# A two-layer decoder trunk on one core: projection banks are evacuated by ScalarE, and evacuations are planned by half steps

**Trace summary.** One profiled execution on the slowest core, in us unless ns is written; L12 is line 12 of the kernel. 1 busy time (PEld: TensorE's weight loads), 2 busy tenths in 40 slices (PEclk: granted clock), 3 DMA queues, 4 the chain that ended last, 5 costly groups with the idle time before them and its releaser, 6 DMA issues. The chain is left out here.

```text
span 1744.2 us, 21412 instructions
## 1 busy us (share of the span) xinstructions
PE 1610.4 (92%) x7536; PEld 956.3 (55%) x7536; DVE 546.2 (31%) x1700; ACT 594.5 (34%) x1561; POOL 499.7 (29%) x484
## 2 busy tenths in 40 slices
PE   6995888889999999999998997999999999999898
PEld 5662354545555555554444475756656657666343
DVE  3405444343312222221222211125344444444121
ACT  4202343334423333331111012235545546455100
POOL 0001242433423232230000200137546556556000
PEclk9996999999999999999999999999999999999999
DMA  7501201000040202005110440300010010000521
GB/s 233 123 0 60 58 1 22 10 13 1 1 121 13 49 1 49 1 18 175 52 52 30 105 143 25 97 14 24 2 36 15 1 37 14 1 1 1 157 72 73
DMA packets 114467, 82.97 MB, mean 48 GB/s; under 512 B 55425, under 2 KB 103681, under 8 KB 113953
## 3 DMA queue, kind: packets, MB, share of 16 engines
q1 hardware_dynamic: 111936, 71.28, 14.8%
q0 software_dynamic: 2400, 10.11, 1.9%
HBM read 68.27 MB, written 11.01 MB: 45 GB/s over the span
## 5 line engine op out<-in xcount | busy, mean ns | idle before, releaser
L682 PE MATMUL PS<-hT,w_slots 128*128 128x512 f32 x864 | 426.8, 595 | 14.0 <-DVE oT L689 6.2
L909 POOL TENSOR_SCALAR work_odd<-work_odd 128x64 f32<-128x64 f32 (+8 forms) x224 | 261.5, 1182 | 212.0 <-DVE work_odd L963 180.2
L909 POOL TENSOR_SCALAR work<-work 128x256 f32<-128x256 f32 (+7 forms) x160 | 196.2, 1227 | 387.4 <-DVE work L960 387.4
L682 PEld LDWEIGHTS PS<-hT,w_slots 128*128 128x128 f32 x864 | 147.5, 190 | 79.4 <-issue 73.3
L871 ACT ACTIVATE work_odd<-PS,work_odd 128x64 f32<-128x64 f32 (+8 forms) x224 | 124.1, 557 | 183.6 <-DVE work_odd L942 160.5
L942 DVE CUSTOM_DVE_ANT_0 PS<-PS,work_odd 128x64 f32<-128x64 f32 (+4 forms) x192 | 105.4, 559 | 246.7 <-PE PS L818 215.2
L871 ACT ACTIVATE work<-PS,work 128x257 f32<-128x257 f32 (+9 forms) x160 | 92.3, 577 | 223.0 <-DVE work L951 129.7
L1052 PE MATMUL PS<-work,oT 128*128 128x512 f32 x384 | 166.0, 592 | 0.7 <-PEq L749 0.7
L818 PE MATMUL PS<-keys,queries 128*128 128x512 f32 (+4 forms) x512 | 133.1, 382 | 0.0
L164 PE MATMUL PS<-hT,w_slots 128*128 128x512 f32 x288 | 126.2, 600 | 3.9 <-PEq L1784 3.0
L1052 PEld LDWEIGHTS PS<-work,oT 128*128 128x128 f32 x384 | 72.4, 190 | 89.4 <-issue 89.4
(11 more groups left out here) (225 smaller groups left out, 1942.9 us busy)
## 6 DMA issues: line engine op xcount, KB each, us to landing
w_slots<-w_mem_kv SPq DMA_DIRECT2D x16, 512.0 KB, 4.2
w_slots<-w_in_odd SPq DMA_DIRECT2D x13, 512.0 KB, 3.9
work<-x SPq DMA_DIRECT2D x8, 512.0 KB, 8.4
w_slots<-w_in_even SPq DMA_DIRECT2D x8, 512.0 KB, 4.2
w_slots<-w_in_even SPq DMA_DIRECT2D x16, 256.0 KB, 3.8
work<-w_out_even SPq DMA_DIRECT2D x8, 512.0 KB, 6.5
work_odd<-x SPq DMA_DIRECT2D x8, 512.0 KB, 4.5
x_scratch<-work_odd SPq DMA_DIRECT2D x8, 512.0 KB, 2.9
```

What stands on the lines that cost most here:

```text
L682: return nc.tensor.matmul(PS[:, bank, :], w[:, m, :], hT[:, m, cut], start=m == 0, stop=m == KT - 1)
L909: ins = nc.gpsimd.tensor_scalar(cut, cut, coef[:, p["col"]:p["col"] + 1], None, ALU.mult)
```

**Starting point.**

| quantity | value |
|---|---|
| median of 3 runs (lowest, highest) | 1745.56 us (1745.16, 1747.0) |
| the profiled execution's own time | 1746.35 us |
| its span in the trace | 1744.2 us |
| busy: TensorE, ScalarE, VectorE, GpSimd | 92%, 34%, 31%, 29% |
| mla, 178 to 484 us: TensorE busy of 306.00 | 273.62 us |
| swa, 484 to 780 us: TensorE busy of 296.00 | 291.52 us |
| nsa, 1130 to 1620 us: TensorE busy of 490.00 | 467.31 us |

**Reference program.**

```python
def even_layer(h, mem_n, pos, table, w_in, ...):
    (c_q, c_kv, k_rope, g_mla, q_swa, k_swa, v_swa, g_swa, q_mem, g_mem) = split_cols(h @ w_in, EVEN_SPLITS)
    o_mla = mla_attention(c_q, c_kv, k_rope, pos, ...) * jax.nn.silu(g_mla)      # 8 heads, causal
    o_swa = banded_attention(q_swa, k_swa, v_swa, pos, table, 128, sinks) * jax.nn.silu(g_swa)
    o_mem = memory_attention(q_mem, mem_n, w_mem_kv) * jax.nn.silu(g_mem)        # 4 heads, 256 memory tokens
    return jnp.concatenate([o_mla, o_swa, o_mem], axis=-1) @ w_out

def odd_layer(h, mem_n, pos, table, w_in, ...):
    (q, k_cmp, v_cmp, k_slc, v_slc, k_win, v_win, g_logit, g_nsa, q_mem, g_mem) = split_cols(h @ w_in, ODD_SPLITS)
    ...                                   # o_nsa: compressed, selected and window branches, mixed by sigmoid(g_logit)
    o_nsa = o_nsa * jax.nn.silu(g_nsa)
    o_mem = memory_attention(q_mem, mem_n, w_mem_kv) * jax.nn.silu(g_mem)
    return jnp.concatenate([o_nsa, o_mem], axis=-1) @ w_out
```

**Modification.** A gate's evacuation used to be tanh(g/2) on ScalarE and then a product on VectorE that read the bank. Now ScalarE does tanh, and a copy of g/2 into the output tile; VectorE multiplies the two in SBUF, and the closing product of a block drops its factor of 0.5. The plan keeps time in modelled microseconds: a bank is held to be free `lag` after its job's last matmul (1.0; 1.6 for gates and keys; 3.0 for queries that VectorE also works on), where it used to be whole or half steps. Evacuations are listed by half steps: a job that ends in half h is evacuated in half h+1 (a second part in h+3), where it used to be the beginning of the next step on ScalarE and the end of the next step on VectorE. VectorE's evacuations of an even half stand ahead of its closing products, those of an odd half behind them. The lines in which TensorE waits for a bank are as they were: for ScalarE's part, and for VectorE's where the job has one.

```diff
--- before.py
+++ after.py
@@ -462,7 +462,7 @@
 
     TP, OB, RING = (4, 6), 5, 32
     QB_ORDER = ((3, 0, 2, 1), (7, 4, 6, 5))
-    WIDE_US, TILE_US, PAIR_US, BURST_US = 0.866, 0.109, 0.117, 0.3
+    WIDE_US, TILE_US, PAIR_US, BURST_US, LAG_US = 0.866, 0.109, 0.117, 0.3, 1.0
 
     ln = lambda kind, qb: dict(mla=P * (qb + 1), slc=P * (qb + 1), win=P * min(qb + 1, 5), swa=P * min(qb + 1, 2),
                                mem=MEM, cmp=NC + 1)[kind]
@@ -555,13 +555,14 @@
             b["step"] = b["units"][-1] + look + 1
             b["before"] = sum(o["units"][-1] < b["units"][0] for o in outs if o is not b)
         steps = len(units) + look + 3
-        cost = [0.0] * steps
+        cost, scores = [0.0] * steps, [0.0] * steps
         for n, u in enumerate(units):
-            cost[n] += u["total"] * u["tr"]["qk_us"]
+            scores[n] = u["total"] * u["tr"]["qk_us"]
+            cost[n] += scores[n]
             cost[n + look] += TILE_US * len(u["tiles"])
         for b in bursts:
             cost[b["step"]] += len(b["products"]) * (PAIR_US if tracks[b["k"]]["halves"] == 2 else 2 * TILE_US) + BURST_US
-        return dict(units=units, bursts=bursts, outs=outs, steps=steps, cost=cost, look=look)
+        return dict(units=units, bursts=bursts, outs=outs, steps=steps, cost=cost, scores=scores, look=look)
 
     def unit_of(plan, k, h, last=False):
         of = [n for n, u in enumerate(plan["units"]) if u["k"] == k and (u["i"], u["c"]) == divmod(h, 2)]
@@ -597,16 +598,17 @@
                 allowance[s] = max(0.0, level - cost[s])
             start = end
 
-        at, free, budget = [], {}, 0.0
+        free, budget, now = {}, 0.0, 0.0
         spots = {}
         ended, bank_of, x = {}, {}, 0
         for j, job in enumerate(jobs):
             if job.get("bank"):
-                bank_of[j], ended[j] = job["bank"], -2
+                bank_of[j], ended[j] = job["bank"], -3
         for half in range(-2, 2 * steps):
             s = half // 2
             if s >= 0:
                 budget += allowance[s] / 2
+                now += plan["scores"][s] if half % 2 == 0 else cost[s] - plan["scores"][s]
             while x < len(work):
                 j, m = work[x]
                 job = jobs[j]
@@ -616,35 +618,36 @@
                 elif budget < job["us"] / 2:
                     break
                 if m == 0:
-                    banks = [b for b in free_banks(s, job) if free.get(b, -9) <= half]
+                    banks = [b for b in free_banks(s, job) if free.get(b, -9.0) <= now]
                     if not banks:
                         break
-                    bank_of[j] = min(banks, key=lambda b: free.get(b, -9))
+                    bank_of[j] = min(banks, key=lambda b: free.get(b, -9.0))
                 if m == job["mm"] - 1:
                     if s < job["not_before"]:
                         break
-                    ended[j] = s
-                    free[bank_of[j]] = 2 * (s + 2) if job.get("dve") else 2 * (s + 1) + 1
+                    ended[j] = half
+                    free[bank_of[j]] = now + job["us"] + job["lag"]
+                now += job["us"]
                 spots.setdefault(half, []).append((j, m))
                 if s >= 0:
                     budget -= job["us"]
                 x += 1
         assert x == len(work), (x, len(work))
         for j in todo:
-            assert ended[j] <= jobs[j]["end_by"], (j, ended[j], jobs[j]["end_by"], jobs[j]["name"])
+            assert ended[j] // 2 <= jobs[j]["end_by"], (j, ended[j], jobs[j]["end_by"], jobs[j]["name"])
         act_at, dve_at = {}, {}
         for j in sorted(ended, key=lambda j: (ended[j], j)):
             for d in range(2):
                 if jobs[j].get(("act", "act2")[d]):
-                    act_at.setdefault(ended[j] + 1 + d, []).append((j, d))
+                    act_at.setdefault(ended[j] + 1 + 2 * d, []).append((j, d))
                 if jobs[j].get(("dve", "dve2")[d]):
-                    dve_at.setdefault(ended[j] + 1 + d, []).append((j, d))
+                    dve_at.setdefault(ended[j] + 1 + 2 * d, []).append((j, d))
         act_n, dve_n = {}, {}
         for at_step, count in ((act_at, act_n), (dve_at, dve_n)):
             for s in sorted(at_step):
                 for e in at_step[s]:
                     count[e] = len(count) + 1
-        assert max([*act_at, *dve_at, 0]) < steps, (max(act_at), steps)
+        assert max([*act_at, *dve_at, 0]) < 2 * steps, (max(act_at), steps)
 
         owner, unit_after, job_after = {}, {}, {}
         for j, job in enumerate(jobs):
@@ -680,14 +683,17 @@
 
         def emit(bank, m):
             return nc.tensor.matmul(PS[:, bank, :], w[:, m, :], hT[:, m, cut], start=m == 0, stop=m == KT - 1)
-        return dict(name=name, role=name, i=i, c=c, mm=KT, us=us, emit=emit)
+        return dict(name=name, role=name, i=i, c=c, mm=KT, us=us, emit=emit, lag=LAG_US)
 
     def gate_job(name, w, tile, i, c, tmp):
         dst = oT[:, tile + i, c * HALF:(c + 1) * HALF]
         job = wide_job(name, w, i, c)
-        job["act"] = lambda bank: nc.scalar.activation(tmp, PS[:, bank, :], ACT.Tanh, scale=0.5)
-        job["dve"] = lambda bank: nc.vector.scalar_tensor_tensor(out=dst, in0=tmp, scalar=1.0, in1=PS[:, bank, :], op0=ALU.add, op1=ALU.mult)
-        job["gate"] = True
+        def on_act(bank):
+            nc.scalar.activation(tmp, PS[:, bank, :], ACT.Tanh, scale=0.5)
+            return nc.scalar.activation(dst, PS[:, bank, :], ACT.Copy, scale=0.5)
+        job["act"] = on_act
+        job["dve"] = lambda bank: nc.vector.scalar_tensor_tensor(out=dst, in0=tmp, scalar=1.0, in1=dst, op0=ALU.add, op1=ALU.mult)
+        job["gate"], job["lag"] = True, LAG_US + 0.6
         return job
 
     def attention_stage(tag, tracks, plan, jobs, roles, role_first, bufs, lead=0, free_banks=lambda s, job: [7], start_roles=(), also_load=None,
@@ -850,8 +856,8 @@
 
             @block.scalar
             def _(act):
-                for s in range(-1, steps):
-                    for j, d in act_at.get(s, []):
+                def evacuate(half):
+                    for j, d in act_at.get(half, []):
                         job = jobs[j]
                         act.wait_ge(fill_done, done_n[j])
                         if d == 0 and j in gates_before:
@@ -861,6 +867,9 @@
                         if d == 0 and "after_pv" in job:
                             act.wait_ge(pv_done, job["after_pv"] + 1)
                         job[("act", "act2")[d]](bank_of[j]).then_inc(fill_act, 1)
+
+                for s in range(-1, steps):
+                    evacuate(2 * s)
                     if 0 <= s < NU:
                         u = units[s]
                         act.wait_ge(max_done, s + 1)
@@ -871,6 +880,7 @@
                             ins = nc.scalar.activation(p_sb[:, p["p"]:p["p"] + w], part_logits(u, p), ACT.Exp, scale=-1.0,
                                                        bias=negmax[:, p["col"]:p["col"] + 1], accum_out=rowsum[:, p["col"]:p["col"] + 1])
                         ins.then_inc(exp_done, 1)
+                    evacuate(2 * s + 1)
                     if 0 <= s - look < NU:
                         for grp in units[s - look]["groups"]:
                             act.wait_ge(tr_done, grp["g"] + 1)
@@ -914,6 +924,17 @@
 
             @block.vector
             def _(dve):
+                def evacuate(half):
+                    for j, d in dve_at.get(half, []):
+                        job = jobs[j]
+                        dve.wait_ge(fill_done, done_n[j])
+                        if "dve_after_act" in job or job.get("gate"):
+                            dve.wait_ge(fill_act, act_n[j, d])
+                        if d == 0 and "after_qk" in job:
+                            dve.wait_ge(qk_done, job["after_qk"] + 1)
+                        job[("dve", "dve2")[d]](bank_of[j]).then_inc(fill_dve, 1)
+                        dve.drain()
+
                 gen = dve.value_load(gen_i[0:1, 0:1], min_val=0, max_val=1) if general_dve else None
                 staged = 0
                 if sinks:
@@ -965,23 +986,15 @@
                         if sinks and u["k"] == 0 and u["i"] + 1 < PAIRS and s - 1 == max(
                                 n for n, x in enumerate(units) if x["k"] == 0 and (x["i"], x["hf"]) == (u["i"], u["hf"])):
                             nc.vector.tensor_copy(PS[:, u["hf"], SINK:SINK + 1], sinks(u["i"] + 1, u["hf"])).then_inc(sink_set, 1)
+                    evacuate(2 * s)
                     for n in bursts_at.get(s, []):
                         b = bursts[n]
                         if b["last"]:
                             at = b["k"] * P
                             dst = oT[:, tracks[b["k"]]["o_tile"] + b["i"], b["qb"] * P:(b["qb"] + 1) * P]
                             dve.wait_ge(pv_done, n + 1)
-                            nc.vector.scalar_tensor_tensor(out=dst, in0=PS[:, OB, at:at + P], scalar=0.5, in1=dst,
```

(20 more changed lines are left out.)

**Outcome.** The kernel now needs 0.74% more time.

The changed kernel takes 1759.61 us (1758.26 to 1760.21) where the kernel before takes 1745.79 us: a ratio of 1.0074, interval 1.0062 to 1.0086, so 13.8 us slower. The span of the profiled execution went from 1744.2 to 1758.1 us.

What follows compares the result with a forecast made beforehand. TensorE was taken to bound the attention stages, with 37.2 us of bank waits as the ceiling. The terms -10.6 (rotary queries) + 5 (gates) - 2 (split queries) + 2 (plain queries) gave -5.6 us, so 1740 us, range 1729 to 1754 us.

Steps and rivals of the forecast that it cites:

- The ceiling: Latent and sparse stages: TensorE's waits for banks, 37.2 us together, 2.1% of the time, taken as all the change can reach.
- The price of the new pacing: In the plan: next job begins about 1.6 us after the last matmul; up to 5 us behind gates, 2 behind plain queries.
- Half of the 21.2 us behind rotary queries: Latent stage: VectorE reads a query's bank half a step or a step earlier, taking away 10.6 us of TensorE's waits.
- Waits behind gates: Both stages: the 10.0 us of waits do not fall and may rise by about 5 us.
- ScalarE's extra copy: Gate evacuation: a copy of about 0.6 us on ScalarE, making the chain tanh, copy, product 0.6 us longer.
- Waits behind split queries: Sparse stage: TensorE's 6.0 us of waits for these banks may fall by 2 us.
- tighter reuse behind plain queries: Banks of plain queries: reusing them sooner costs some 2 us more.
- The slower case: Lags too short throughout: 40 gates and about 30 query jobs wait 0.5 us more each, about 1759 us; slower had 0.29.

**Why the prediction was wrong.**

**The main cause.** The kernel is 13.8 us slower because the new pacing costs more (34.5 us) than the new places of the evacuations bring (23.5 us). The pacing is the rule by which the plan holds a bank (the part of PSUM that a projection is written to, until ScalarE and VectorE have evacuated it) busy for a modelled number of microseconds. The chain of kernels: 1745.8 us before; 1748.6 us with the extra copy alone; 1725.1 us with the copy and the half-step places; 1759.6 us with the pacing too. That is +2.8, -23.5 and +34.5 us, taken in this order; the old places with the new pacing were not timed. Between the traces of the last two, the latent stage is 15.9 us longer (283.3 to 299.2 us) and the sparse stage 18.7 us (504.4 to 523.1 us).

**How the pacing costs time in the sparse stage.** A step of a stage has two halves: TensorE computes logits in the even one, and in the odd one a burst (products with the values), where one is due, and transposes; projection matmuls (jobs) are put behind the logits or behind the transposes. A burst waits for ScalarE's copies of the transposed probabilities, and those come at the end of a chain (logits, extreme, exponential, copy) that TensorE outruns unless projection matmuls stand in between. The plan's clock jumps little at an even half step (the logits) and much at an odd one (burst and transposes), 77 against 180 modelled us over the stage, so a bank mostly "comes free" at an odd one, behind the burst. Jobs that begin at an even half step went from 21 of 30 to 7. Bursts with no projection matmul in the three half steps before them, here called uncovered, went from 8 to 13, where TensorE waits 14.6 us for 3.3 us. That is 11.3 us, and the stage's idle time with the new pacing is 11.3 us longer than with the old one (41.1 for 29.8 us); the rest of the 18.7 us is busy time (7.4 us). The worst case is plain in TensorE's timeline. Before, 14 records of a gate's matmuls (L682) stand ahead of the burst (L835), which does not wait:

```profile
1411.23 4.53 PE L682 MATMUL PS<-hT,w_slots 128*128 128x512 f32 x10 [1.06 <-DVE queries L1679]
1415.60 0.60 PE L846 MATMUL PS<-consts,work_odd 128*128 128x128 f32 x4
1416.03 1.02 PE L682 MATMUL PS<-hT,w_slots 128*128 128x512 f32 x2
1416.49 1.02 PE L818 MATMUL PS<-keys,queries 128*128 128x64 f32 x4
1417.35 1.02 PE L682 MATMUL PS<-hT,w_slots 128*128 128x512 f32 x2
1418.30 1.09 PE L835 MATMUL PS<-work_odd 128*64 128x128 f32 x16
```

After, the same burst (the 52nd of the stage's 96, now L841) waits 4.33 us, and the same gate's matmuls (L685, x14) come right behind it:

```profile
1414.38 0.70 PE L824 MATMUL PS<-keys,queries 128*128 128x64 f32 x4
1419.41 1.98 PE L841 MATMUL PS<-work_odd 128*64 128x128 f32 x16 [4.33 <-ACT work_odd L890]
1421.32 0.69 PE L852 MATMUL PS<-consts,work_odd 128*128 128x128 f32 x2
1421.80 7.40 PE L685 MATMUL PS<-hT,w_slots 128*128 128x512 f32 x14
```

With the lags of this stage halved, which changes the plan and nothing else, the uncovered bursts were 8 again, their waits 3.3 us, the stage 512.4 us and the whole 1750.5 us. It did not come back to 504.4 us, since TensorE then waits for banks: 12.6 us behind gates and 5.1 us behind split queries.

**The waits brought longer busy time with them.** The prediction counted waits alone. Around the worst wait, the windows view of the changed kernel shows the granted clock (the third column from the end) at 0.67, then 0.86. Between 1417.5 and 1424.2 us it is 0.50, which is 1.2 GHz, the lower of TensorE's two levels. The last row is the kernel before around the same burst, at 1.00:

```profile
1415.20:1421.80 6.60, 2.39 (x18) 2.06 (x19) 2.57 (x13) 3.51 (x11) 2.40 (x3) 0.67 0.00 0
1417.50:1424.20 6.70, 4.79 (x21) 3.07 (x22) 1.88 (x12) 2.19 (x8) 1.82 (x2) 0.50 0.00 0
1422.00:1430.00 8.00, 8.00 (x21) 3.63 (x20) 0.30 (x3) 0.38 (x1) 0.00 (x0) 0.86 0.00 0
```

```profile
1411.10:1418.30 7.20, 7.07 (x22) 3.42 (x22) 2.47 (x11) 2.01 (x6) 1.29 (x1) 1.00 0.01 1
```

Three more stretches of the sparse stage, 3.3 or 3.4 us each, stand at 0.50 (from 1127.4, 1280.9 and 1400.4 us); just before the last two, bursts had waited 2.84 and 2.30 us. Against the kernel before, the stage lost 14.4 us to idle time and 6.4 us to longer busy time. It worked the other way in the latent stage, where with the old pacing the busy time fell from 273.8 us (the copy alone) to 264.9 us as its waits went. But idle time is not always charged like this. With the lags of the sparse stage halved, the stage was idle for 36.5 us, 9.9 us more than before the change, and yet busy for 475.89 us, as before, at a clock of 1.00; its longest wait was 2.0 us. Without TensorE's wait for VectorE's part of a gate it was idle for 37.0 us and busy for 480.84 us, at 0.98; its longest wait was 4.3 us. The Trainium skill, "TensorE: Matmul & The Clock Gate", section "HAM oscillation — how this bites in real kernels", describes matmuls that start at the throttled clock behind gaps of idle time; this trace agrees, with 0.50 from within the gap of 4.33 us on.

**The steps, one by one.**

- The ceiling. The prediction took the 37.2 us that TensorE waited for banks as all that the change could reach. That was the step that failed. These waits did fall, to 13.0 us. But the change also moves matmuls and ScalarE's work between the exponentials and the copies, and so reaches the waits of bursts for these copies: 9.6 us before, 37.3 us after (13.9 + 23.4). The prediction had no term for this.
- The price of the new pacing. The plan was to let the next job begin sooner (some 1.6 us after a bank's last matmul, where it left a whole step), for up to 5 us behind gates and 2 us behind plain queries. This failed too: with the pacing alone put back, the kernel was 34.5 us faster. And in the sparse stage's plan the next job on a bank does not begin sooner: on average 3.4 half steps after the last job's end, where it was 3.2, and behind split queries 4.7 for 3.2. In the latent stage's plan it does (about 4.0 for 5.3).
- Half of the 21.2 us behind rotary queries was to go: right side, too small. They fell to 2.7 us. With the half-step places and the old pacing they fell to 2.9 us (2.5 + 0.4), so it is the earlier reading of the bank that brought this, as the prediction argued.
- Waits behind gates were not to fall, and perhaps to rise by about 5 us: nearly right in sum; 10.0 us became 9.7 us (3.8 to 5.1 us in the latent stage, 6.2 to 4.6 us in the sparse one). It saw that TensorE still waits for VectorE's part of a gate, although VectorE no longer reads the bank. That left-over wait costs 13.3 us in all: without it the kernel took 1746.26 us. The Trainium skill, "PSUM — Partial Sum Buffer", section "PSUM bank collisions raise a hardware error", asks for a semaphore guard between engines that touch one bank. A product that reads SBUF alone touches none, so by that rule the wait is not needed.
- ScalarE's extra copy was given no price beyond those 5 us: right. Alone it costs 2.8 us.
- Waits behind split queries were to fall by 2 us: they fell by 5.4 us. The added 2 us for tighter reuse behind plain queries did not come: all waits for a bank behind ScalarE's copies of keys, values and plain queries were 2.8 us before and 3.1 us after.
- The slower case that it named, 1759 us if the lags are too short throughout, has the measured time but not its cause; that the two agree is luck. It counted on bank waits that grow, and they fell by 24.2 us. In the sparse stage the uncovered bursts came from lags that are too long in the model's microseconds; halving them won 9.1 us.

**What stays open.** The places of the evacuations have a share in the waits of uncovered bursts: with every evacuation in an even half step the 13 waited 11.0 us, not 14.6 us. No run shows which gaps bring the lower clock. In the latent stage the pacing costs 15.9 us: 9.2 us more idle time and 6.7 us more busy time. Its uncovered bursts rose from 2 to 6, with waits of 6.9 us for 1.3 us, and waits behind gates from 1.5 to 5.1 us. No run took these apart. Halved lags change both the start of the jobs and their evacuations' places, so the fall from 9.0 to 4.4 us behind odd-half evacuations was not isolated.

**What to carry to other kernels.**

When filler work is placed between the steps of a pipeline, it does two jobs: it uses the engine, and it hides the latency of the other engines at the spot where it stands. So a rule for when a buffer is free is also a rule for which waits are covered; count, ahead of time, the consumers that have no filler before them (here 8 of 96 became 13, and their waits went from 3.3 to 14.6 us). And when several ideas go in together, time them apart: here two of the three parts, the copy and the half-step places, made the kernel 1.3% faster, and all three made it 0.7% slower. After a buffer's reader has moved to another engine, take its old wait out as well (13.3 us here).

**What the runs showed of the hardware.**

A gap in TensorE's work can cost more than its length. Taking out 9.7 us of waits behind gates made the kernel 13.3 us faster; the two stages lost 9.0 us of idle time and 3.5 us of busy time. The busy time of the same matmuls in the latent stage moved between 264.9 and 275.9 us over these kernels, and rose with the stage's idle time (18.4 us and 42.6 us). It need not: the sparse stage was busy for 475.7 us with 26.6 us of idle time and for 475.9 us with 36.5 us. Where it was busy for 482.0 us, four stretches of 3.3 to 6.7 us stood at a granted clock of 0.50. VectorE's product of 128 x 512 took 693 ns with both operands in SBUF and 680 ns with one in PSUM, so moving it out of PSUM saved nothing on VectorE. In the latent stage it was 765 and 675 ns.
